# A weight unit's matmuls in a new order: all eight 512-column ones, then all eight 256-column ones

## The chip, the cores and the metric

The kernel runs on one core of a Trainium2 chip. The metric is device time in microseconds (us) for one execution. The times before come from three runs.

## What is computed

A trunk of two layers over 256 tokens of width 2048. Each layer is a token mixer, a cross-attention into 256 memory tokens, and a gated ConvFFN; layer 0 mixes with multi-head latent attention (MLA), layer 1 with stick-breaking attention. Cut to what matters here, the reference is a row of products with weight matrices, in float32:

```python
for i in range(DEPTH):                                   # 2 layers
    h = _rmsnorm(x, norm_mix[i])
    x = x + (_mla(h, ...) if i % 2 == 0 else _stick_breaking(h, w_qkv, w_o))
    x = x + _mem_cross_attn(_rmsnorm(x, ...), _rmsnorm(mem, ...), w_q, w_kv, w_o)
    x = x + _conv_ffn(_rmsnorm(x, norm_ffn[i]), ffn_w_in[i], ...)   # 2048 -> 2 x 5632 -> 2048
return _rmsnorm(x, norm_final)
```

## The kernel before

Features lie on the partitions and tokens on the free axis. All weights come from one stream of 802 units. A unit is 128 x 1024 floats (0.5 MB): eight 128 x 128 blocks. Products run on TensorE in the type fp32r. To keep accuracy, each operand is split in two parts: a weight block into `w_hi` (rounded by ScalarE) and `w_lo` (the rest, by VectorE), an activation into its high part (columns 0 to 255 of an operand tile) and its low part (columns 256 to 511).

The stream passes through a ring of four slots (`RING`), three units ahead of TensorE (`AHEAD`):

- SyncE issues the DMA of a unit into `w_raw` when `lo_split` says that VectorE is done with the unit four before.
- ScalarE's `split(v)` (line 519) waits for the DMA and for `chunks_done` to say that TensorE has finished the whole of unit v - 4; it writes `w_hi` and raises `hi_split`.
- VectorE's `split(v)` (line 929) waits for `hi_split`, writes `w_lo`, and raises `lo_split`.
- TensorE's `unit(v, ...)` multiplies. In most phases a unit holds four output tiles of 128 features (index j) times two blocks of the contraction (index k), and each output tile has its own PSUM bank.

For one block with `parts=2` there is one matmul of `w_hi` with 512 moving columns (both parts of the activation at once, line 1424) and one of `w_lo` with the 256 columns of the high part (line 1431), so a unit has eight of each. With `parts=1` the 512-column matmul is two of 256 columns (lines 1426 and 1427). Each matmul is preceded by its weight load. `then_inc(chunks_done, 1)` stands on the last matmul of each output tile. In the stick-breaking q and k phases a unit has two output tiles times four blocks, so four 512-column matmuls of one tile stand in a row, and then four 256-column ones. `token_unit` (lines 1446 to 1448), used for the value projections, has the weights as moving operand; the change does not touch it.

The two parts of a tile's sum lie in the left and right halves of a bank. ScalarE copies the right half out (`take_low`, line 526), VectorE adds it to the left half (`take_sum`, line 935). Both are called after `split(v + 3)` in the program of their engine. `free(j)` in `unit` waits, at a phase's first unit, until the sums of the phase that last used bank j have been taken. Some units wait for an activation's low part (`op_lo`) before `unit` is called. Every engine works through its own instructions in program order.

The plan of the stream has 647 units with eight 512-column matmuls: 583 with four output tiles (FFN gate, up and most of down, the mixers' output projections, the memory keys) and 64 with two (stick-breaking q and k). 56 units go through `token_unit`; the rest have `parts=1`.

Of the kernel before, what the change touches and what calls it, by code (L numbers as in the profile page):

```python
# [33 lines left out]
P = 128  # L34
# [145 lines left out]
def build(nc, stream, x_in, mem_in, pos_in, cols_in, mats_in, masks_in, out):  # L180
# [3 lines left out]
    with ctx:  # L184
# [3 lines left out]
        def sem(name):  # L188
            return ctx.enter_context(nc.semaphore(name))
# [70 lines left out]
        banks = [ctx.enter_context(nc.psum_tensor(f"bank{i}", [P, 512], f32)) for i in range(8)]  # L260
# [3 lines left out]
        hi_split = sem("hi_split")  # L264
        lo_split = sem("lo_split")
# [1140 lines left out]
        def _(pe):  # L1406
            mm = nc.tensor.matmul

            def unit(v, ks, width, bank_of, operand, first, last, free=None, at=HERE, parts=2, only=None):

                s = v % RING
                pe.wait_ge(lo_split, at.unit(v + 1))
                for j in range(width // P) if only is None else (only,):
                    if first and free:
                        free(j)
                    bank = banks[bank_of(j)]
                    for i, k in enumerate(ks):  # L1420
                        c = i * width + j * P
                        a = operand(k)
                        if parts == 2:
                            mm(bank[:, :], w_hi[:, s, c:c + P], a, start=first and i == 0, stop=False)  # L1424
                        else:
                            mm(bank[:, 0:TOK], w_hi[:, s, c:c + P], a[:, 0:TOK], start=first and i == 0, stop=False)  # L1426
                            mm(bank[:, 0:TOK], w_hi[:, s, c:c + P], a[:, TOK:2 * TOK], start=False, stop=False)  # L1427
                    for i, k in enumerate(ks):
                        c = i * width + j * P
                        a = operand(k)  # L1430
                        ins = mm(bank[:, 0:TOK], w_lo[:, s, c:c + P], a[:, 0:TOK], start=False, stop=last and i == len(ks) - 1)  # L1431
                    ins.then_inc(chunks_done, 1)
# [40 lines left out]
            def group(phase, ks_total, bank0, operand, free, ready=None, after=None, at=HERE, parts=2):  # L1473

                v0 = PLAN[phase][0]
                n = ks_total // 2
                for l in range(n):
                    if ready:
                        ready(2 * l + 1)
                    unit(v0 + l, (2 * l, 2 * l + 1), 4 * P, lambda j: bank0 + j, operand, l == 0, l == n - 1, free, at, parts)  # L1480
                    if after:
                        after(l)
# [45 lines left out]
            def mla_stage(p, at, attend):  # L1528
# [10 lines left out]
                if p == 0:  # L1539
                    pe.wait_ge(op_lo, OP0["cq"] + LT)  # L1540
                unit(v0, latents, P, lambda j: 7, from_cq, True, True, free_r, at, 1)
                if attend:
                    pe.wait_ge(scaled, at.scaled(4 * p))
# [3 lines left out]
                def free_q(j):  # L1547
                    if p:
                        pe.wait_ge(scaled, at.scaled(4 * p + j - 1))
                    else:  # L1550
                        summed(PLAN["memk0"][2] + j)
                unit(v0 + 1, latents, 2 * P, lambda j: qb + j, from_cq, True, True, free_q, at, 1)
                rot(p + 1 if p else 0, 7, at)
                if attend:
# [308 lines left out]
            with pe.Fori(0, PAIRS // 2 - 1) as it:  # L1863
                at = At(it, units=8, chunks=14, tiles=10, heads=4)
# [13 lines left out]
            with pe.Fori(0, PAIRS // 2 - 1) as it:  # L1878
                at = At(it, units=24, chunks=48, tiles=8, heads=4, products=16)
# [113 lines left out]
```

## Time and profile before

| what | value |
|---|---|
| median of three runs | 2366.1 us (2365.14 to 2366.59) |
| the profiled execution | 2366.02 us |
| its span, first to last instruction | 2364.1 us, so 1.9 us lie around it |
| TensorE's granted clock over the span | 0.999 of full speed |
| TensorE busy (matmuls) | 2347.4 us, 99% of the span |

A matmul's record is longer than the distance from its start to the next one's start, since matmuls overlap; so the share of 99% does not say how fast TensorE goes. The distance from start to start (called a step below) is what adds up to the span.

### The profile page before, as it was taken

To read this page: it belongs to the slowest core of one execution; us is meant where nothing else is said; L and a number is where in the kernel's file an instruction comes from. 1 tells how busy PE (TensorE), PEld (TensorE's weight loads), DVE (VectorE), ACT (ScalarE), POOL (GpSimd) and SP (SyncE) were. 2 spreads that over 40 slices of the span, in tenths; PEclk is the share of its full clock that TensorE was granted. 3 is DMA by queue.
4 is the path that set the end of the run, shared out by engine and by line. 5 is a ranking of instruction groups with operands and counts; after the bars stand their busy time and mean duration, and the time that the engine had idled before them with its cause. 6 is when DMAs were issued, how large, how long until landed. Compare 5 with 4: busy or idle time off the path is not lost.

```text
span 2364.1 us, 41582 instructions
## 1 busy us (share of the span) xinstructions
PE 2347.4 (99%) x14424; PEld 2094.4 (89%) x14424; DVE 1678.6 (71%) x2480; ACT 1247.1 (53%) x1906; POOL 272.7 (12%) x275
## 2 busy tenths in 40 slices
PE   9999999999999999999999999999999999999998
PEld 9899899888888888889999998899888888888887
DVE  8876878777777776555755556779778778785554
ACT  7544555555555554443544455455556556554443
POOL 5102415000000001110420000315000000001110
PEclk9999999999999999999999999999999999999999
DMA  7534555555555656555554545545556555555553
GB/s 274 180 134 143 199 169 175 189 186 188 194 186 182 196 186 210 188 187 187 181 178 168 169 164 171 190 161 179 189 180 199 188 177 199 191 179 196 188 189 130
DMA packets 120471, 432.46 MB, mean 183 GB/s; under 512 B 13360, under 2 KB 15664, under 8 KB 120368
## 3 DMA queue, kind: packets, MB, share of 16 engines
q1 hardware_dynamic: 118208, 424.73, 53.4%
q0 software_dynamic: 1440, 5.24, 0.7%
q8 instruction: 71, 1.16, 0.2%
q10 hardware_dynamic: 720, 1.06, 0.1%
q14 instruction: 32, 0.26, 0.0%
HBM read 428.88 MB, written 2.10 MB: 182 GB/s over the span
## 4 chain that ended last, share of the span: by engine, by line
PE 95%; DVE 3%; DMA 1%; ACT 0%; issue 0%; DVEq 0%; SPq 0%; ACTq 0%
PE bank L1424 50%; PE bank L1431 28%; PE bank L1426 3%; PE bank L1427 3%; PE bank L1446 2%; PE bank L1448 2%; PE bank L1447 2%; DVE w_lo L929 1%; DMA w_raw<-stream 1%; PE bank L1515 1%; DVE act L952 0%; PE bank L1506 0%; PE bank L1516 0%; DVE h L952 0%; PE bank L1495 0%; PE bank L1601 0%
## 5 line engine op out<-in xcount | busy, mean ns | idle before, releaser
L929 DVE TENSOR_TENSOR w_lo<-w_raw,w_hi 128x1024 fp32r<-128x1024 f32 x802 | 1003.5, 1254 | 517.3 <-ACT w_hi L519 515.7
L519 ACT ACTIVATE w_hi<-w_raw 128x1024 fp32r<-128x1024 f32 x802 | 845.1, 1057 | 722.2 <-PE bank L1431 644.0
L1424 PE MATMUL bank<-h,w_hi 128*128 128x512 f32 x3360 | 1036.9, 396 | 0.0
L1431 PEld LDWEIGHTS bank<-h,w_lo 128*128 128x128 f32 x3632 | 655.3, 188 | 137.3
L1431 PE MATMUL bank<-h,w_lo 128*128 128x256 f32 x3632 | 694.6, 279 | 0.0
L1424 PE MATMUL bank<-act,w_hi 128*128 128x512 f32 x1816 | 571.5, 396 | 0.2 <-issue 0.2
L1424 PEld LDWEIGHTS bank<-h,w_hi 128*128 128x128 f32 x3360 | 521.1, 189 | 11.9
L1431 PEld LDWEIGHTS bank<-act,w_lo 128*128 128x128 f32 x2304 | 414.3, 189 | 80.6
L1431 PE MATMUL bank<-act,w_lo 128*128 128x256 f32 x2304 | 448.5, 279 | 0.0
L1424 PEld LDWEIGHTS bank<-act,w_hi 128*128 128x128 f32 x1816 | 276.5, 189 | 0.7 <-issue 0.4
L439 POOL TENSOR_TENSOR sq<-x 128x256 f32<-128x256 f32 x86 | 98.2, 1142 | 336.7 <-DVE x L996 332.6
L853 ACT ACTIVATE act<-tmp 128x256 f32 (+1 forms) x88 | 36.8, 418 | 180.8 <-DVE tmp L1331 180.8
L843 ACT ACTIVATE tmp<-tmp,cols 128x256 f32<-128x256 f32 x176 | 104.7, 595 | 47.0 <-DVE tmp L946 46.8
L1426 PE MATMUL bank<-act,w_hi 128*128 128x256 f32 x488 | 128.3, 288 | 0.0
L1427 PE MATMUL bank<-act,w_hi 128*128 128x256 f32 x488 | 125.7, 283 | 0.0
L437 POOL TENSOR_TENSOR acc<-x 128x256 f32<-128x256 f32 x6 | 4.6, 761 | 947.4 <-DVE x L996 947.4
L935 DVE TENSOR_TENSOR tot<-low,bank 128x256 f32<-128x256 f32 x272 | 112.5, 414 | 0.0
L1322 DVE SCALAR_TENSOR_TENSOR tmp<-tmp,cols 128x256 f32<-128x256 f32 x176 | 85.3, 485 | 23.9 <-DVE tmp L1319 1.7
L526 ACT ACTIVATE low<-bank 128x256 f32<-128x256 f32 x276 | 99.4, 366 | 3.1 <-DVE attn L935 1.6
L1426 PEld LDWEIGHTS bank<-act,w_hi 128*128 128x128 f32 x488 | 93.4, 191 | 1.8
L441 POOL TENSOR_TENSOR acc<-acc,sq 128x256 f32<-128x256 f32 x98 | 93.1, 950 | 7.7
L1427 PEld LDWEIGHTS bank<-act,w_hi 128*128 128x128 f32 x488 | 93.5, 192 | 0.1
(174 smaller groups left out, 1967.2 us busy)
## 6 DMA issues: line engine op xcount, KB each, us to landing
w_raw<-stream SPq DMA_DIRECT2D x802, 512.0 KB, 3.3
tmp<-mem_in POOLq DMA_DIRECT2D x8, 512.0 KB, 4.7
out<-gained SPq DMA_DIRECT2D x2, 640.0 KB, 3.1
x<-x_in SPq DMA_DIRECT2D x4, 256.0 KB, 4.7
x<-x_in SPq DMA_DIRECT2D x2, 512.0 KB, 8.6
attn<-mem_in POOLq DMA_DIRECT2D x2, 512.0 KB, 7.8
out<-gained SPq DMA_DIRECT2D x1, 512.0 KB, 2.6
cols<-cols_in ACTq DMA_DIRECT2D x1, 420.5 KB, 5.3
```

The source lines that it names most:

```text
L439: step(nc.gpsimd.tensor_tensor(sq[:, :], tile, tile, ALU.mult))
L441: step(nc.gpsimd.tensor_tensor(acc[:, :], acc[:, :], sq[:, :], ALU.add))
L519: nc.scalar.activation(w_hi[:, s, :], w_raw[:, s, :], ACT.Copy).then_inc(hi_split, 1)
L526: nc.scalar.activation(low[:, t % 2, :], banks[bank][:, TOK:2 * TOK], ACT.Copy).then_inc(low_copied, 1)
L843: nc.scalar.activation(conv[:, j % 2, :], u_ext[:, j % 2, 2:TOK + 2], ACT.Identity, scale=conv_col(2, 4 * g + j + is_up * FT, it), bias=co ...
L929: nc.vector.tensor_tensor(w_lo[:, s, :], w_raw[:, s, :], w_hi[:, s, :], ALU.subtract).then_inc(lo_split, 1)
L935: nc.vector.tensor_tensor(to, low[:, t % 2, :], banks[bank][:, 0:TOK], ALU.add).then_inc(tile_summed, 1)
L1322: nc.vector.scalar_tensor_tensor(conv[:, j % 2, :], u_ext[:, j % 2, 0:TOK], conv_col(0, c, it), conv[:, j % 2, :], ALU.mult, ALU.add).then ...
L1424: mm(bank[:, :], w_hi[:, s, c:c + P], a, start=first and i == 0, stop=False)
L1426: mm(bank[:, 0:TOK], w_hi[:, s, c:c + P], a[:, 0:TOK], start=first and i == 0, stop=False)
L1427: mm(bank[:, 0:TOK], w_hi[:, s, c:c + P], a[:, TOK:2 * TOK], start=False, stop=False)
L1431: ins = mm(bank[:, 0:TOK], w_lo[:, s, c:c + P], a[:, 0:TOK], start=False, stop=last and i == len(ks) - 1)
```

## The change

In `unit`, TensorE first waits for `hi_split` alone and issues the matmuls with `w_hi` of all output tiles; then it waits for `lo_split` and issues the matmuls with `w_lo` of all output tiles. Instructions, operands and banks are the same; only the order and the waits differ.

```diff
                 s = v % RING
-                pe.wait_ge(lo_split, at.unit(v + 1))
-                for j in range(width // P) if only is None else (only,):
+                pe.wait_ge(hi_split, at.unit(v + 1))
+                tiles = range(width // P) if only is None else (only,)
+                for j in tiles:
                     if first and free:
                         free(j)
                     bank = banks[bank_of(j)]
...
                         else:
                             mm(bank[:, 0:TOK], w_hi[:, s, c:c + P], a[:, 0:TOK], start=first and i == 0, stop=False)
                             mm(bank[:, 0:TOK], w_hi[:, s, c:c + P], a[:, TOK:2 * TOK], start=False, stop=False)
+                pe.wait_ge(lo_split, at.unit(v + 1))
+                for j in tiles:
+                    bank = banks[bank_of(j)]
                     for i, k in enumerate(ks):
                         c = i * width + j * P
                         a = operand(k)
```

What follows in that loop, the `w_lo` matmul and `then_inc(chunks_done, 1)`, is unchanged.

## Rows read from the trace of the kernel before

**Rows 1.** The page, part 4: the chain that ended last, by engine.

```profile
PE 95%; DVE 3%; DMA 1%; ACT 0%; issue 0%; DVEq 0%; SPq 0%; ACTq 0%
```

**Rows 2.** Waits of TensorE: us in total, times, longest us.

```profile
PE bank L1426 <- DVE w_lo L929: 0.6, 2, 0.4
...
PE bank L1424 <- issue: 0.2, 1, 0.2
```

**Rows 3.** Timeline of TensorE in FFN down: start us, us to the last end.

```profile
1001.07 0.63 PE L1424 MATMUL bank<-act,w_hi 128*128 128x512 f32 x2
1001.54 0.39 PE L1431 MATMUL bank<-act,w_lo 128*128 128x256 f32 x2
1001.76 0.63 PE L1424 MATMUL bank<-act,w_hi 128*128 128x512 f32 x2
...
1003.62 0.40 PE L1431 MATMUL bank<-act,w_lo 128*128 128x256 f32 x2
1003.85 0.63 PE L1424 MATMUL bank<-act,w_hi 128*128 128x512 f32 x2
...
1009.43 0.63 PE L1424 MATMUL bank<-act,w_hi 128*128 128x512 f32 x2
```

**Rows 4.** Timeline of TensorE in stick-breaking q and k, where runs are four long.

```profile
1204.04 1.09 PE L1424 MATMUL bank<-h,w_hi 128*128 128x512 f32 x4
1204.97 0.63 PE L1431 MATMUL bank<-h,w_lo 128*128 128x256 f32 x4
1205.44 1.09 PE L1424 MATMUL bank<-h,w_hi 128*128 128x512 f32 x4
...
1206.85 1.09 PE L1424 MATMUL bank<-h,w_hi 128*128 128x512 f32 x4
```

**Rows 5.** Timeline of TensorE: two long runs of 512 columns in the memory values.

```profile
342.89 0.39 PE L1448 MATMUL bank<-w_hi,act 128*128 128x512 f32 x1
...
343.80 0.39 PE L1446 MATMUL bank<-w_hi,act 128*128 128x512 f32 x1
...
349.22 0.40 PE L1447 MATMUL bank<-w_lo,act 128*128 128x512 f32 x1
...
351.07 0.39 PE L1446 MATMUL bank<-w_hi,act 128*128 128x512 f32 x1
...
354.25 0.39 PE L1448 MATMUL bank<-w_hi,act 128*128 128x512 f32 x1
```

**Rows 6.** Timeline of TensorE in memory output, all of 256 columns.

```profile
360.99 0.28 PE L1426 MATMUL bank<-act,w_hi 128*128 128x256 f32 x1
...
363.87 0.28 PE L1426 MATMUL bank<-act,w_hi 128*128 128x256 f32 x1
```

**Rows 7.** Timeline of ScalarE, VectorE and TensorE's weight loads, in FFN down.

```profile
1001.33 1.06 ACT L519 ACTIVATE w_hi<-w_raw 128x1024 fp32r<-128x1024 f32 x1 [1.06 <-PE bank L1431]
1003.14 1.21 DVE L929 TENSOR_TENSOR w_lo<-w_raw,w_hi 128x1024 fp32r<-128x1024 f32 x1
1004.09 0.19 PEld L1431 LDWEIGHTS bank<-act,w_lo 128*128 128x128 f32 x1
```

**Rows 8.** Timelines of VectorE and TensorE in the first stages.

```profile
29.01 0.39 PE L1426 MATMUL bank<-h,w_hi 128*128 128x256 f32 x1 [0.30 <-DVE h L952]
51.56 1.76 DVE L929 TENSOR_TENSOR w_lo<-w_raw,w_hi 128x1024 fp32r<-128x1024 f32 x1
53.38 0.39 PE L1426 MATMUL bank<-h,w_hi 128*128 128x256 f32 x1 [0.17 <-DVE w_lo L929]
63.29 0.48 PE L1464 MATMUL bank<-acc,mats 128*128 128x256 f32 x1 [0.68 <-DVE attn L946]
```

**Rows 9.** Groups of matmuls by line: busy us, mean ns of one.

```profile
L1424 PE MATMUL bank<-h,w_hi 128*128 128x512 f32 x3360 | 1036.9, 396 | 0.0
L1424 PE MATMUL bank<-act,w_hi 128*128 128x512 f32 x1816 | 571.5, 396 | 0.2 <-issue 0.2
```

**Rows 10.** Waits of ScalarE: us in total, times, longest us.

```profile
ACT w_hi L519 <- PE bank L1431: 644.0, 472, 2.5
```

## The prediction, made before the changed kernel was run

> **What bounds the kernel now.** I read the chain that ended last first: 95% of it is TensorE [rows 1]. So the next question is whether TensorE waits or works. Its waits answer that: on low weight parts 0.6 us in two waits over the whole span, on the 512-column line 0.2 us in one [rows 2]. A wait shorter than a matmul's overlap does not show there, so the third view is TensorE's timeline, read by starts. In FFN down, three units run from 1001.07 to 1009.43: 8.36 us, 2.787 us a unit, with no gap between units [rows 3]. Within a unit, two 512-column matmuls (H) take 0.47 us of starts and two 256-column ones (L) 0.22 to 0.23 us [rows 3]. The kernel is bound by TensorE's steps; a change that only moves waits has under 1 us to win there, and the time will follow the steps.
>
> **What the change can touch.** Nothing is added to the matmuls or removed: per unit 8 H and 8 L stay, with their 16 weight loads. What moves is the order, HHLL four times against 8 H and then 8 L; what is added is one wait per call of `unit`. The two 512-column groups hold 3360 + 1816 = 5176 matmuls [rows 9], which is 647 units of eight: 583 with four tiles and 64 with two.
>
> **The order.** The trace of before has no run of eight, but it has the pieces. A step is not fixed: it depends on what ran before.
> - Runs of four, in stick-breaking q and k: four H take 0.93 us (1204.04 to 1204.97), four L 0.47 us (1204.97 to 1205.44), and the two halves of a unit 2.81 us (1204.04 to 1206.85) [rows 4]. That is the same work as a unit of FFN down, and 0.02 us longer. So longer runs have not been cheaper so far.
> - A long run of H alone: in the memory values, eight steps from 349.22 take 1.85 us, 0.231 each, and the fourteen from 351.07 to 354.25 take 3.18 us, 0.227 each. In another run four steps are 0.91 us (342.89 to 343.80) [rows 5]. H starts slowly after a switch and settles at 0.227.
> - A long run of 256 columns: 24 steps in 2.88 us, 0.120 each [rows 6]. In runs of two they are 0.11 to 0.115 [rows 3]. L starts quickly after a switch and settles at 0.120.
>
> So a unit of after is: first four H 0.93 [rows 4], the other four H 0.91 [rows 5], first four L 0.475 (half of 2.81, less 0.93) [rows 4], the other four L 4 x 0.120 = 0.48 [rows 6]. Sum 2.795 us. Against 2.787 that is +0.008 us, times 583 units = +4.7 us. The 64 units of stick-breaking go from 2.81 to 2.795: -1.0 us. Sum of the order: +3.7 us. The bounds: settled steps from the first matmul on, 8 x 0.227 + 8 x 0.120 = 2.776, so -0.011 x 583 - 0.034 x 64 = -8.6 us; and H that never settles, 8 x 0.2325 (all as the first four) + 0.955 = 2.815, so +0.028 x 583 + 0.005 x 64 = +16.6 us. I take the sum of the pieces, since each is from the nearest row for its place in the run.
>
> The Trainium skill ("TensorE: Matmul & The Clock Gate", section "Back-to-back issue gap") gives an isolated step as columns / 2.4 GHz plus 2.5 ns: 215.8 ns for 512 columns and 109 ns for 256, by which the order changes nothing and the sum of this part would be 0. The trace does not agree: 0.227 us and 0.120 us in settled runs, and other steps after a switch.
>
> Units with `parts=1` and the MLA units have 256 columns throughout; every step is 0.120 [rows 6] in either order: 0.
>
> **The added wait.** At each unit's start the first load already carries a wait, and costs nothing: the L pair before a unit's start takes 0.23 us (1003.62 to 1003.85), the pair within a unit 0.22 (1001.54 to 1001.76) [rows 3]. The new wait is on the first low load. A low load starts with the matmul before it: at 1004.09, 0.23 us before its own matmul [rows 3, 7]; it then has an H of 0.23 us over it. For the wait to bite, `lo_split` would have to be late. In FFN down the high part of the unit three ahead is made at 1001.33, its low part is done at 1003.14 + 1.21 = 1004.35 [rows 7], and TensorE starts that unit at 1009.43 [rows 3]: 5.1 us early, 6.9 us before its first L. If that cover were gone, all that stands behind the wait on TensorE's queue would stand too, the next units and all small attention matmuls among them. Value 0; below nothing is excluded because the wait of before was also met; above, the load's 0.19 us [rows 7] for each of some 755 calls, at worst.
>
> **The earlier start on `hi_split`.** It can help only where a unit now starts late because of `w_lo`: the waits named so sum to 0.6 us [rows 2], perhaps 2 us with the parts that overlap hides. These lie in the first 60 us. One of the starts there, at 29.01, waits for an activation's low part [rows 8], and that wait stays in front. Another, at 53.38, does stand on a low weight part, done at 53.32 [rows 8]; it would go. But at 63.29 TensorE waits 0.68 us for VectorE's latents in any case [rows 8], and VectorE's chain up to there does not depend on TensorE's early start. What is won before is waited there. Value 0, bound -2 us.
>
> **Signals that come later.** `chunks_done` of tile 0 comes after 8 H and 2 L (2.08 us) where it came after 0.70 us: 1.4 us later; tiles 1 and 2 0.9 and 0.5 us later, tile 3 as before. Their readers are the sums on ScalarE and VectorE. In both programs these stand behind `split` of the unit three ahead, and ScalarE's `split` waits for the end of the whole unit: 644.0 us in 472 waits [rows 10]. So the readers come after tile 3 in any case, and the slots of the ring, SyncE's DMAs and POOL's squares see no change. Cost 0. Without that cover the sums would be up to 1.4 us later, and `free(j)` next, which has a whole phase of slack in the FFN: it asks for sums that are two phases old. `free(j)` itself is asked up to 0.69 us earlier (bank 3 after 6 H instead of three quarters of a unit); TensorE shows no wait there now beyond 0.2 us [rows 2]. Cost 0.
>
> **Sum.** 2366.0 (profiled execution, 0.1 us under the median) + 3.7 + 0 + 0 + 0 = 2369.7 us, +0.16%. I count 0.2% (4.7 us) as what a measurement here can tell from no change.
>
> **The rivals.**
> - Runs never settle (slower): H after a longer L run keeps 0.2325 through all eight. For it: four H in a row are all near that, and units with runs of four are longer than those of two [rows 4]. Against it: long H runs settle after at most eight steps [rows 5]. It decides from some 0.009 us per unit on. 2366.0 + 16.6 = 2383 us.
> - The new wait exposes the low load (slower): the load can no longer run under the last H. For it: that H must be followed by a load with a condition, which before occurs only after L in these units. Against it: starts of units [rows 3]. It decides from 0.006 us per call; at worst 755 x 0.19 = 143 us, 2510 us.
> - Fewer switches are cheaper (faster): all steps settled, 2366.0 - 8.6 = 2357 us. For it: the settled sum, 2.776, is under 2.787 [rows 3, 5, 6]. Against it: runs of four [rows 4].
> - The order is indifferent and the change does nothing: 2366 us. For it: the steps differ by a per cent only.
>
> **Chances.** The forecast 0.57, never settling 0.15, exposed load 0.04, settled at once 0.14, indifferent 0.10. The forecast's own range follows from its second four H: 0.908 (settled) to 0.92 (the rest of the eight slow steps, 1.85 less 0.93), so 2368 to 2376 us [rows 4, 5]; some 0.22 of its 0.57 lies above 2370.7. Slower 0.22 + 0.15 + 0.04 = 0.41, same 0.35 + 0.10 = 0.45, faster 0.14. The range reaches into both neighbours: 2359 to 2381 us, leaving out the exposed load and the ends.
>
> **What would show it.** In the timeline of FFN down: rows of 8 H and 8 L; the distance from one 8 H to the next 2.795 us (forecast), 2.815 (never settling), 2.776 (settled), 2.787 (indifferent); H from run start to L start 1.84; L 0.955. TensorE's waits should lose those on `w_lo` and gain as much at line 1464. An exposed load would show as a step over 0.25 us from the eighth H to the first L. The prediction is wrong if steps after a run of eight start in a state that no row here shows, or if a wait appears at `free(j)`.

## The result and the profile after

| kernel | median us | range, executions | against before (95% interval) |
|---|---|---|---|
| before | 2365.9 | 2363.89 to 2368.4, 20 | |
| after | 2369.56 | 2368.67 to 2371.07, 20 | 1.0017 (1.001 to 1.0023) |

After is 3.7 us longer. The forecast was 2369.7 us. The profiled execution's span is 2367.4 us against 2364.1. The page of after, its first line, the chain by engine, and ScalarE's group of line 519:

```profile
span 2367.4 us, 41582 instructions
...
PE 95%; DVE 3%; DMA 1%; ACT 1%; issue 0%; POOL 0%; ACTq 0%; DVEq 0%; SPq 0%; POOLq 0%
...
L519 ACT ACTIVATE w_hi<-w_raw 128x1024 fp32r<-128x1024 f32 x802 | 845.1, 1057 | 725.5 <-PE bank L1435 653.0
```

TensorE is still 95% of the chain [rows 1], and ScalarE still waits for the end of a unit, 653.0 us against 644.0 [rows 10]. The end is set as before: by TensorE's steps. In after, the 512-column matmul with both parts is line 1425, with one part lines 1427 and 1428, the low one line 1435, the statistics' matmul line 1468.

TensorE's timeline of after in FFN down (start us, us to the last end), which answers to [rows 3]:

```profile
1001.79 2.00 PE L1425 MATMUL bank<-act,w_hi 128*128 128x512 f32 x8
1003.63 1.11 PE L1435 MATMUL bank<-act,w_lo 128*128 128x256 f32 x8
1004.58 2.00 PE L1425 MATMUL bank<-act,w_hi 128*128 128x512 f32 x8
...
1012.96 0.63 PE L1425 MATMUL bank<-act,w_hi 128*128 128x512 f32 x2
```

From the first run of eight to the fifth are 11.17 us, 2.79 us a unit; H takes 1.84 us from run start to L start, L 0.95. In nanoseconds, read from the single records of 450 to 1050 and 1700 to 2280 us, a unit is 2793.3 ns in after and 2786.7 ns in before, in both layers and in every unit of these stretches. The eight H steps of after are 233, 236, 228, 233, 231, 227, 227, 227 ns, its L steps 113, 119 and six of 120. Before alternates: H 233, 236, L 116, 113, then H 233, 231, L 113, 119 ns. H is dearest after a switch and settles; L is cheapest after a switch and settles upward. Eight settled H and eight settled L would be 2773.3 ns.

The same in counts: matmuls in 600 us of layer 0's FFN and 580 us of layer 1's (the column behind the count is the granted clock; it is 1.00, the upper of its two levels, 2.4 GHz, in both kernels, so the clock has no part in the difference). Before, then after:

```profile
450.00:1050.00 600.00, 600.00 (x3447) 1.00 0.58 191
1700.00:2280.00 580.00, 580.00 (x3331) 1.00 0.56 189
```

```profile
450.00:1050.00 600.00, 600.00 (x3440) 1.00 0.57 191
1700.00:2280.00 580.00, 580.00 (x3323) 1.00 0.56 188
```

0.20% and 0.24% fewer matmuls go through in the same time; 2793.3 / 2786.7 is 0.24% as well.

TensorE's waits of after, which answer to [rows 2]:

```profile
PE bank L1427 <- DVE h L952: 2.2, 3, 1.1
...
PE bank L1427 <- ACT w_hi L519: 0.7, 1, 0.7
PE bank L1425 <- DVE attn L969: 0.5, 1, 0.5
```

The waits for `w_lo` are gone. The first row of these is in the first stages, the last is new, and both come up again below. A stop that matmuls still running cover has no row here; one such comes up below as well.

### The profile page after: what moved, and what is told of

It reads as the page before. It is cut to its first block, busy times and chain, and to the rows that moved or that the text cites. A ratio compares the mean times of both kernels' runs of the same rounds, so it can differ in the third digit from the quotient of the medians.

```text
span 2367.4 us, 41582 instructions
## 1 busy us (share of the span) xinstructions
PE 2349.1 (99%) x14424; PEld 2109.3 (89%) x14424; DVE 1677.7 (71%) x2480; ACT 1248.5 (53%) x1906; POOL 271.3 (11%) x275
## 4 chain that ended last, share of the span: by engine, by line
PE 95%; DVE 3%; DMA 1%; ACT 1%; issue 0%; POOL 0%; ACTq 0%; DVEq 0%; SPq 0%; POOLq 0%
PE bank L1425 50%; PE bank L1435 29%; PE bank L1427 3%; PE bank L1428 3%; PE bank L1450 2%; PE bank L1452 2%; PE bank L1451 2%; DVE w_lo L929 1%; DMA w_raw<-stream 1%; PE bank L1519 1%; PE bank L1510 0%; DVE act L952 0%; PE bank L1520 0%; PE bank L1605 0%; PE bank L1499 0%; PE bank L1500 0%
## 5 line engine op out<-in xcount | busy, mean ns | idle before, releaser
L519 ACT ACTIVATE w_hi<-w_raw 128x1024 fp32r<-128x1024 f32 x802 | 845.1, 1057 | 725.5 <-PE bank L1435 653.0
L1425 PE MATMUL bank<-h,w_hi 128*128 128x512 f32 x3360 | 844.2, 393 | 0.0
L1425 PEld LDWEIGHTS bank<-h,w_hi 128*128 128x128 f32 x3360 | 604.1, 189 | 108.3
L1435 PEld LDWEIGHTS bank<-h,w_lo 128*128 128x128 f32 x3632 | 493.4, 190 | 32.8
L1435 PE MATMUL bank<-h,w_lo 128*128 128x256 f32 x3632 | 506.6, 282 | 0.0
L1425 PE MATMUL bank<-act,w_hi 128*128 128x512 f32 x1816 | 456.3, 393 | 0.6 <-DVE attn L969 0.5
L1425 PEld LDWEIGHTS bank<-act,w_hi 128*128 128x128 f32 x1816 | 326.4, 189 | 60.0 <-DVE attn L969 1.0
L1435 PEld LDWEIGHTS bank<-act,w_lo 128*128 128x128 f32 x2304 | 311.6, 191 | 17.7
L1435 PE MATMUL bank<-act,w_lo 128*128 128x256 f32 x2304 | 323.8, 282 | 0.0
L1427 PE MATMUL bank<-act,w_hi 128*128 128x256 f32 x488 | 122.7, 288 | 0.0
L1428 PE MATMUL bank<-act,w_hi 128*128 128x256 f32 x488 | 120.1, 283 | 0.0
L1427 PEld LDWEIGHTS bank<-act,w_hi 128*128 128x128 f32 x488 | 93.3, 191 | 1.8
L1428 PEld LDWEIGHTS bank<-act,w_hi 128*128 128x128 f32 x488 | 93.4, 191 | 0.1
```

The source lines that it names most:

```text
L519: nc.scalar.activation(w_hi[:, s, :], w_raw[:, s, :], ACT.Copy).then_inc(hi_split, 1)
```

## The experiments

The theory: the time follows the order of column counts on TensorE alone, through steps that depend on what ran before. Its rival: the added wait, the earlier start or the later signals set the time, and the order is indifferent. The new order also changes which PSUM bank follows which; runs_of_four bears on that. The diffs are against `unit` of before, cut where `...` stands.

The ratios are each against executions of before taken beside that run. For runs_of_one and mixed_runs the ratio lies between two groups of executions and stands for neither.

| run | median us | range, executions | against before (95%) | unit in the FFN, us |
|---|---|---|---|---|
| order_only | 2369.95 | 2368.46 to 2371.81, 11 | 1.0018 (1.0009 to 1.0027) | 2.793 |
| waits_only | 2365.72 | 2363.69 to 2368.11, 11 | 1.0001 (0.9992 to 1.001) | 2.787 |
| signals_late | 2365.88 | 2364.1 to 2368.14, 11 | 1.0 (0.9991 to 1.0009) | 2.787 |
| runs_of_four | 2377.9 | 2376.01 to 2379.05, 5 | 1.005 (1.0037 to 1.0063) | 2.807 |
| runs_of_one | 2374.17 | 2373.72 to 2387.39, 6 | 1.0058 (1.0038 to 1.0078) | 2.827 and 2.773 |
| runs_of_16 | 2364.1 | 2362.85 to 2365.16, 11 | 0.9991 (0.9982 to 1.0) | 2.783 |
| runs_of_32 | 2362.33 | 2361.09 to 2363.78, 11 | 0.9985 (0.9976 to 0.9994) | 2.778 |
| mixed_runs | 2380.09 | 2373.65 to 2386.01, 6 | 1.0063 (1.0047 to 1.008) | 2.820 and 2.780 |
| survey | 2368.84 | 1 | | several |
| survey_2 | 2376.62 | 1 | | several |

### The order without the waits: order_only

```diff
                 pe.wait_ge(lo_split, at.unit(v + 1))
-                for j in range(width // P) if only is None else (only,):
+                tiles = range(width // P) if only is None else (only,)
+                for j in tiles:
                     ...                                  # the w_hi matmuls
+                for j in tiles:
+                    bank = banks[bank_of(j)]
                     for i, k in enumerate(ks):           # the w_lo matmuls
```

> The order of the change alone: all 512-column matmuls first, then all 256-column ones, but with the old single wait for the low parts at the unit's start and none between. Theory of the steps (a step depends on the runs before it): a unit of FFN down stays at 2.793 us as with the whole change, the end is 583 x 0.006 = 3.5 us over the kernel before, some 2369.5, or up to 1 us later than with the whole change because the first unit starts later again. Rival, the added wait: the unit falls back to 2.787 and the time to 2366.

Its timeline of TensorE in FFN down:

```profile
1001.63 2.00 PE L1425 MATMUL bank<-act,w_hi 128*128 128x512 f32 x8
...
1012.80 0.40 PE L1425 MATMUL bank<-act,w_hi 128*128 128x512 f32 x1
```

Four units take 11.17 us, as in after, and the ratio is after's. The whole effect is there without the new waits.

### The waits without the order: waits_only

```diff
-                pe.wait_ge(lo_split, at.unit(v + 1))
+                pe.wait_ge(hi_split, at.unit(v + 1))
                 ...
+                    if j == tiles[0]:
+                        pe.wait_ge(lo_split, at.unit(v + 1))
                     for i, k in enumerate(ks):           # the w_lo matmuls
```

> The waits of the change alone: the old order (two of 512, two of 256), with the wait for the high parts at the unit's start and the wait for the low parts before the first 256-column matmul. Theory of the steps: unit 2.787 us, time 2366 less at most 1 us from an earlier first unit. Rival, the added wait: some 0.006 us per unit more, unit 2.793, time near 2369.5.

```profile
1000.08 0.63 PE L1425 MATMUL bank<-act,w_hi 128*128 128x512 f32 x2
...
1008.44 0.63 PE L1425 MATMUL bank<-act,w_hi 128*128 128x512 f32 x2
```

Three units of this timeline take 8.36 us, 2.787 each, as in [rows 3]. From 118 us on every matmul starts 0.3 us earlier than in before, and this distance stays the same within 0.1 us to the end. A wait that is met on the first low load costs nothing, 755 times over; nothing of the earlier start on `hi_split` beyond these 0.3 us reaches the end, and they are within what the first stages vary by.

### Signals late without either: signals_late

```diff
-                    ins.then_inc(chunks_done, 1)
+                ins.then_inc(chunks_done, len(tiles))    # once, after the last tile
```

> Order and wait of the kernel before, but the last output tile of a unit signals for all of them, so the signals of the first three tiles come up to 2.1 us later than before (1.4 us with the change). Theory of the steps: nobody reads them earlier, 2365 to 2366, no change. Rival, late signals: at least what the change cost, 2369 or more.

ScalarE's main wait in it:

```profile
ACT w_hi L519 <- PE bank L1432: 643.0, 471, 2.5
```

Here all four signals of a unit come at its end, later than in after, and nothing moves: the wait is 643.0 us against 644.0 [rows 10], the ratio 1.0.

### Runs of four: runs_of_four

```diff
-                pe.wait_ge(lo_split, at.unit(v + 1))
+                pe.wait_ge(hi_split, at.unit(v + 1))
                 ...
+                some = 4 // len(ks) if len(ks) < 4 else 1
+                for t in range(0, len(tiles), some):
+                    for j in tiles[t:t + some]:          # the w_hi matmuls
                         ...
+                    if t == 0:
+                        pe.wait_ge(lo_split, at.unit(v + 1))
+                    for j in tiles[t:t + some]:          # the w_lo matmuls
                         ...
```

> The waits of the change, but the 512-column matmuls of two output tiles and then their 256-column ones, so runs are four long as in stick-breaking q and k. Theory of the steps: the unit takes what it takes there, 2.80 to 2.81 us, longer than with runs of eight: 583 x 0.016 to 0.023 = 9 to 13 us over before less 1 us, some 2375 to 2378. Rival, a cost that grows with the run's length (late signals, a later wait): between before and the change, 2366 to 2369.5, unit 2.787 to 2.793.

```profile
1000.65 1.09 PE L1427 MATMUL bank<-act,w_hi 128*128 128x512 f32 x4
1001.58 0.64 PE L1438 MATMUL bank<-act,w_lo 128*128 128x256 f32 x4
...
1006.27 0.63 PE L1427 MATMUL bank<-act,w_hi 128*128 128x512 f32 x2
```

A unit is 2.81 us (two take 5.62), as stick-breaking's in [rows 4]: the FFN pays what the other stage pays for the same order, so it is the order and not the stage. The banks do not matter either: four H lie in one bank in stick-breaking and in two banks here, for the same unit. 583 x (2.8067 - 2.7867) = 11.7 us was to be lost, and some 12 us was.

### Runs of one: runs_of_one

```diff
-                pe.wait_ge(lo_split, at.unit(v + 1))
+                pe.wait_ge(hi_split, at.unit(v + 1))
                 ...
                     for i, k in enumerate(ks):
                         ...                              # the w_hi matmul of block i
-                    for i, k in enumerate(ks):
-                        c = i * width + j * P
-                        a = operand(k)
+                        if j == tiles[0] and i == 0:
+                            pe.wait_ge(lo_split, at.unit(v + 1))
                         ins = mm(...)                    # the w_lo matmul of block i
```

> The waits of the change, but 512 and 256 columns in turn, one of each. No row of before shows this. Theory of the steps: a run of one is too short to leave the state after a switch; if what a switch costs shrinks with the run (27 ns per unit in runs of four, 11 in runs of two over the settled 2.776) the unit lies at 2.776 to 2.787 us and the time at 2359 to 2366. Rival, a fixed price per switch (16 switches in place of 8): from runs of two 2.7 ns per pair of switches, so 22 ns over 2.776 = 2.798, time 2372.

The time fell outside what either theory expected (2359 to 2366, and 2372). The timeline of TensorE has one row for each matmul; every eighth H, in layer 0's FFN and then in layer 1's:

```profile
605.02 0.40 PE L1425 MATMUL bank<-h,w_hi 128*128 128x512 f32 x1
...
607.85 0.40 PE L1425 MATMUL bank<-h,w_hi 128*128 128x512 f32 x1
...
1805.34 0.39 PE L1425 MATMUL bank<-h,w_hi 128*128 128x512 f32 x1
...
1808.11 0.39 PE L1425 MATMUL bank<-h,w_hi 128*128 128x512 f32 x1
```

The same code, on the same shapes, takes 2.83 us for eight pairs in layer 0 and 2.77 us in layer 1. The counts say it for whole stretches:

```profile
450.00:1050.00 600.00, 600.00 (x3398) 1.00 0.58 188
1700.00:2280.00 580.00, 580.00 (x3348) 1.00 0.58 190
```

In layer 0 that is the fewest matmuls of all kernels timed here, in layer 1 the most, both at a granted clock of 1.00. The six executions fall in two groups as well, four at 2373.72 to 2374.42 us and two at 2386.32 and 2387.39, all at a mean granted clock of 0.998 to 0.999; the profile is of the first group. So the step of alternating matmuls has two values, and something other than the order picks one.

### Longer runs: runs_of_16 and runs_of_32

In runs_of_16 every other unit begins with its low part, so that two low parts and then two high parts stand together:

```diff
+                low_first = v % 2 == 1 and not first
+                if low_first:
+                    pe.wait_ge(lo_split, at.unit(v + 1))
+                    low_part()
+                    high()                               # signals chunks_done here
+                else:
+                    pe.wait_ge(hi_split, at.unit(v + 1))
+                    high()
+                    pe.wait_ge(lo_split, at.unit(v + 1))
+                    low_part()
```

> As the change, but every odd unit takes its 256-column matmuls first, so two units share a switch and runs are 16 long. Theory of the steps: the settled unit is 8 x (0.2267 + 0.1200) = 2.7733 us and one run of H plus one of L costs 20 ns over it (2.7933 with the change), so 10 ns per unit: 2.783, 583 x -0.0033 and 64 x -0.02 against before, -3 us, 2362. Rival, a cost that grows with the run's length: over 2.793, time over 2369.

```profile
1003.87 3.82 PE L1428 MATMUL bank<-act,w_hi 128*128 128x512 f32 x16
1007.52 2.08 PE L1441 MATMUL bank<-act,w_lo 128*128 128x256 f32 x16
1009.43 3.82 PE L1428 MATMUL bank<-act,w_hi 128*128 128x512 f32 x16
```

Two units take 5.56 us, 2.78 each. In runs_of_32 the FFN's units go in pairs, and every other pair is mirrored:

```diff
+                if parts == 2 and not ready and not after:
+                    for l in range(0, n, 2):             # l % 4 == 2: low parts first
+                        two_units(v0 + l, ..., low_first=l % 4 == 2)
+                    return
```

> As runs_of_16, and where a phase allows it (472 of 583 units) two units are taken together: 16 matmuls of 512 columns, 16 of 256, and the next pair mirrored, so runs are 32 long. Theory of the steps: 5 ns per unit over the settled 2.7733, so 2.778 in the FFN: 472 x -0.008, 111 x -0.003 and 64 x -0.02 against before, -5.5 us, 2360. Rivals: a cost that grows with the run's length, over 2369; or slots of the ring that come free too late, waits of TensorE on ScalarE and VectorE, over 2366.

```profile
1002.83 7.44 PE L1427 MATMUL bank<-act,w_hi 128*128 128x512 f32 x32
1010.11 4.00 PE L1440 MATMUL bank<-act,w_lo 128*128 128x256 f32 x32
1013.95 7.44 PE L1427 MATMUL bank<-act,w_hi 128*128 128x512 f32 x32
...
1025.06 1.32 PE L1427 MATMUL bank<-act,w_hi 128*128 128x512 f32 x5
```

Eight units take 22.23 us, 2.779 each. This kernel is shorter than both: ratio 0.9985 (0.9976 to 0.9994), -3.5 us. The units are as expected in both kernels, but the times are 1 to 2 us over what was expected (-3 and -5.5 us). Part of that are two stops at `free(j)`, 1.0 us in all, as in after (told below). Against 2773.3 ns settled, a unit of after pays 20 ns, one of runs_of_16 10 ns, one of runs_of_32 5 ns: 20 ns for each run of H with its run of L, whatever their length from eight on. Runs of four pay 16.7 ns (2806.7 less 2773.3, over two), runs of two 3.3 ns (2786.7 less 2773.3, over four). That is why eight lies between: one switch at 20 costs more than four at 3.3, and less than two at 16.7.

### One order with several run lengths: mixed_runs, survey, survey_2

In mixed_runs all 647 units go H L H L H L H L H H L L H H L L, to see whether a run of two puts the alternating pairs on their short step.

> Wait and signals as before, one order in all 647 units: four times one of 512 and one of 256 columns, then two and two twice. In the survey this order held 2.780 us per unit through a whole phase. Theory of the steps: 583 x -0.0067 and 64 x -0.023 against before, -5.4 us, 2360 to 2361, and one value of the unit in every phase of the FFN. Rival, a state set by what came before a phase, as with runs of one: 2.820 in some phases, 2366 or more.

```profile
450.00:1050.00 600.00, 600.00 (x3407) 1.00 0.58 188
1700.00:2280.00 580.00, 580.00 (x3340) 1.00 0.59 190
```

Again more per microsecond in layer 1 than in layer 0 (5.76 against 5.68), units of 2.780 and 2.820 us, and executions in two groups (2373.65 to 2375.54 and 2384.63 to 2386.01). One value and some 2360 us were expected, two values and more time came: these runs of two do not set the step back.

In survey each FFN phase has an order of its own.

> Eight orders in one kernel, each held for a whole phase of the FFN, with the single wait of before at each unit's start: one and one; two and two once per unit, then one and one; three and three; one and one with the 256 columns first; two and two shifted by one; four and four shifted by two; six and six, then two and two; four times one and one, then two and two twice. Theory of the steps: the mean of a unit depends on the order and on the state in which a phase is entered; runs of one show 2.773 in one layer and 2.827 in the other with the same code, and an order that has runs of two in each unit holds one value in both layers. Rival, the order alone: every order has one value, runs of one too, whichever phase came before. The time says little, some 2365 to 2385.

Rows of its timeline of TensorE, at starts eight units apart in the first three and 22 apart in the last two:

```profile
515.17 0.39 PE L1436 MATMUL bank<-h,w_hi 128*128 128x512 f32 x1
...
537.56 0.40 PE L1436 MATMUL bank<-h,w_hi 128*128 128x512 f32 x1
...
559.93 0.40 PE L1436 MATMUL bank<-h,w_hi 128*128 128x512 f32 x1
...
2169.79 0.40 PE L1436 MATMUL bank<-act,w_hi 128*128 128x512 f32 x1
...
2230.96 0.40 PE L1436 MATMUL bank<-act,w_hi 128*128 128x512 f32 x1
```

| order of a unit | us a unit, survey |
|---|---|
| HL x 8 | 2.773, and 2.827 in layer 1's first phase |
| LH x 8 | 2.773 in layer 0's first phase of it, 2.827 in all others |
| HHLL + HL x 6 | 2.777 and 2.817 in turn (2.799 over eight: 515.17 to 537.56) |
| HHHLLL x 2 + HHLL | 2.797 (537.56 to 559.93) |
| HHHHHHLLLLLLHHLL | 2.780 (2169.79 to 2230.96) |
| HLLH x 4 | 2.787 |
| HHLLLLHH x 2 | 2.807 |

The theory expected that an order with runs of two in each unit holds one value; HHLL + HL x 6 took two in turn, in every phase of both layers.

survey_2 asks whether the way in picks the step: a phase of H L pairs after one that ends in H (layer 0), or a unit that ends in L H (layer 1).

> Runs of one in the FFN's gate and up phases, with the last unit of each phase (layer 0) or its last pair alone (layer 1) taken with the 256 columns first, so that a phase ends in 512 columns and the next begins with 512: two in a row without two of 256 beside them. In the survey a phase of runs of one that was entered so held 2.773 in both layers. Theory of the steps with a state: units of 2.773 in all these phases but the last unit of each. Rival: units of 2.827 again. In four phases of FFN down other orders are held: mixed_runs' order and its two halves exchanged, six times one and one and then two and two, and six and six then two and two.

In layer 0 the up phases ran at 2.773 and the gate phases, but for the first, at 2.827, in turn; in layer 1 all ran at 2.827. So "in by H after H" does not pick the short step, and that idea fell. Layer 0's FFN down ran the order of mixed_runs at 2.820, 22 units here:

```profile
936.31 0.40 PE L1436 MATMUL bank<-act,w_hi 128*128 128x512 f32 x1
...
998.35 0.40 PE L1436 MATMUL bank<-act,w_hi 128*128 128x512 f32 x1
```

The same order ran at 2.780 in survey's layer 1. Of the other three orders here, HHLLHHLL + HL x 4 ran at 2.820 behind it, HL x 6 + HHLL at 2.776 and 2.818 in turn, and HHHHHHLLLLLLHHLL at 2.780, as in survey.

## Why the prediction was right

**The order.** Right, piece by piece: first four H 0.930 us (forecast 0.93), the other four 0.911 (0.91), L 0.472 and 0.480 (0.475 and 0.48); the sum is 2.793 for 2.795. Before is 2.7867 for 2.787, so the term is 583 x 0.0067 = +3.9 us for +4.7. Its pieces are off by up to 2.5 ns each, which is less than rows printed to a hundredth of a us can tell, but 583 times over makes the 0.8 us. order_only has the order without the new wait, and it has the whole effect; waits_only and signals_late, which have the rest, are at 0.

**Stick-breaking.** Mis-sized: -0.6 us for -1.0, by the start of the same matmuls in both kernels before and behind the 64 units. The timeline of after there:

```profile
1206.08 2.00 PE L1425 MATMUL bank<-h,w_hi 128*128 128x512 f32 x8
1207.92 1.11 PE L1435 MATMUL bank<-h,w_lo 128*128 128x256 f32 x8
1208.87 0.60 PE L1519 MATMUL bank<-attn 128*128 128x256 f32 x2
```

The unit itself is the forecast's (1206.08 to 1208.87, 2.79 us). The old price was taken from one place, 2.81 [rows 4]. Over all of these units the gain is 9.7 ns each (0.62 / 64) where the forecast had 15: 13.3 ns in the first units, which follow each other directly, and less where small attention matmuls stand between units and break the runs.

**The added wait and the later signals.** 0 each, as forecast, shown by waits_only and signals_late within 0.1%.

**The earlier start.** 0, as forecast, as far as waits_only can tell (0.9992 to 1.001, some 2 us either way), but not by the way that the prediction named. It let the gain be waited at the statistics' matmul, line 1464 (now 1468); the wait for `attn` there, 0.68 us before [rows 8], has no row in after. There are waits at the activation's low parts instead. The first stages of TensorE in after:

```profile
17.41 0.38 PE L1427 MATMUL bank<-h,w_hi 128*128 128x256 f32 x1 [0.88 <-DVE h L952]
...
21.62 0.39 PE L1427 MATMUL bank<-h,w_hi 128*128 128x256 f32 x1 [1.08 <-DVE h L952]
```

The waits for `w_lo` (0.6 us) became waits for `h`, 2.2 us in three against 0.3 in the one of before [rows 8]. But order_only, which has the old wait, has 1.3 us of them in two, so the rows do not show that it is the gain that is waited there. Up to 118 us the profiled executions of the changed kernels lie -1.0 to +1.8 us from that of before, so a smaller gain there can't be excluded.

**`free(j)`.** The step that failed: "cost 0" was +1.0 us, in two stops. The prediction had named a wait at `free(j)` as a sign that it is wrong, and such waits appeared. What was wrong is that it read the slack from a list of waits and from the FFN alone. The larger stop costs 0.7 us. In the first unit of layer 1's output projection TensorE's timeline of after shows it between the sixth and the seventh H, and VectorE's shows what ended it:

```profile
1447.94 1.63 PE L1425 MATMUL bank<-act,w_hi 128*128 128x512 f32 x6
1450.12 0.73 PE L1425 MATMUL bank<-act,w_hi 128*128 128x512 f32 x2 [0.54 <-DVE attn L969]
...
1449.64 0.42 DVE L969 TENSOR_SCALAR attn<-bank 128x258 f32<-128x258 f32 x1
```

Before, VectorE's instruction and TensorE's first H on bank 3:

```profile
1449.05 0.42 DVE L969 TENSOR_SCALAR attn<-bank 128x258 f32<-128x258 f32 x1
...
1449.54 0.71 PE L1424 MATMUL bank<-act,w_hi 128*128 128x512 f32 x2
```

VectorE was done at 1449.47 and TensorE's first H on bank 3 started at 1449.54: 0.07 us of slack. In after bank 3 is asked six H into the unit and not three quarters through it, 0.69 us earlier as the prediction had it, and that is more than 0.07. order_only has the same wait (0.5 us, one); waits_only has not.

The smaller stop has no row in the list of waits, since the matmuls before it cover it. It is in the first unit of layer 1's memory keys, whose third bank VectorE still empties. After, TensorE's run of eight H and VectorE's two instructions:

```profile
1420.49 2.33 PE L1425 MATMUL bank<-act,w_hi 128*128 128x512 f32 x8
...
1420.69 0.88 DVE L1005 TENSOR_SCALAR attn<-bank,rstd_x 128x256 f32<-128x256 f32 x2 [0.57 <-PE bank L1452]
```

Before, VectorE's two and TensorE's first H on the third bank:

```profile
1420.46 0.88 DVE L1005 TENSOR_SCALAR attn<-bank,rstd_x 128x256 f32<-128x256 f32 x2 [0.57 <-PE bank L1448]
...
1421.65 0.63 PE L1424 MATMUL bank<-act,w_hi 128*128 128x512 f32 x2
```

Elsewhere eight H show 2.00 us; here they show 2.33. The bank was asked 0.31 us after VectorE was done (1421.34), and the new order asks 0.46 us earlier: four H into the unit and not half through it. The matmuls behind this unit lose 0.3 us in after, and as much in order_only.

**The sum.** From 118 us to the end the same matmuls fall 4.2 us behind in after, and 4.2 in order_only; the terms give 3.9 - 0.6 + 1.0 = 4.3. The forecast's +3.7 met the measured 3.7 with one term 0.8 too high, one that saved 0.4 less than forecast, and 1.0 put at nothing; the 0.5 us between 4.2 and 3.7 lies within what the first 118 us vary by. Its likeliest case was the right one, and its last digits are luck.

**The rivals.** "Never settles" is false of runs of eight (settled from the sixth H on) and true of runs of four. "Settled at once" is false: 20 ns a unit are paid. "Indifferent" is refuted by order_only, "exposed load" by waits_only and by after's runs of eight, whose eighth H keeps the settled step (227 ns).

## What to carry to other kernels

Where TensorE sets the end, a reordering of matmuls of two widths is a change of its steps: price it from the steps after a switch and in settled runs, in the trace of the kernel at hand, and multiply by the units. Grouping by kind is not better by itself: here runs of two beat four and eight, and of the even runs only 16 and 32 beat two, by 0.09% (the interval reaches 0) and 0.15%. When an order asks for a buffer sooner, read the slack at its last user, in every phase and not in the longest alone; a list of waits does not hold waits that are met by a hair, nor stops that running matmuls cover.

## What was not expected of the hardware

A matmul's step depends on more than the matmul before it: in a run of eight H the steps are 236, 228, 233, 231, 227 ns, each after an H. The cost of a switch from L to H and back is 3.3 ns in runs of two, 16.7 in runs of four and 20 from eight on.

For alternating matmuls the step has two values: eight pairs take 2.773 or 2.827 us at the same granted clock of 1.00, in runs_of_one for some 200 units without a change, and executions of one kernel fall in two groups some 10 to 13 us apart. The stretch after which the steps repeat (half a unit in before, a unit in after, two in runs_of_16, four in runs_of_32, three pairs in the slower alternation) is a multiple of 6.67 ns in each. Orders of runs of two or more showed one value wherever they ran; the two values came with the orders that hold runs of one. What picks the value was not found: the order of a phase, the kind of its last matmul and the run before it do not by themselves (survey, survey_2, mixed_runs). One regularity stays open: both orders with a single HHLL in a unit of pairs took the two values in turn from unit to unit, and those with two kept one value through a phase, as if each run of two switched the value; no run was made to test that. And HHHHHHLLLLLLHHLL at 2.780 us is 7 ns over the settled 2.773, less than the 17 to 20 that one run of four or eight costs, so these costs are a description of equal runs and no law.

The Trainium skill ("TensorE: Matmul & The Clock Gate", section "Back-to-back issue gap") gives an isolated step as a function of the columns alone. The runs do not agree: if steps added up by it, all these kernels would take the same time, and order_only alone is 1.0018 (1.0009 to 1.0027).
